# Head 0's keys and values spread over 14 slots, four low parts moved from GpSimd to VectorE, and the last two output tiles taken row tile by row tile

## The chip, the cores and the metric

The kernel runs on the 8 cores of one Trainium2 chip. There is no traffic between cores: each core computes 256 of the 2048 output rows by itself. The metric is the device time in microseconds of the slowest core. TensorE is called PE below, VectorE DVE, ScalarE ACT, GpSimd POOL; SP is the engine that issues the DMAs.

## What is computed

One decoder layer on x (2048 tokens, 1024 channels, float32), with three token mixers that read one normalised input:

```
h = rmsnorm(x, norm_g); proj = h @ w_in
a: u = a_val * sigmoid(a_gate); u = causal_conv31(u) + b; u = silu(layernorm(u))
   y_a = (u * silu(a_z)) @ w_a_out
b: per head of 4: o = (softmax(q1 k1) - lam * softmax(q2 k2)) v, causal
   y_b = (rmsnorm(o, subln_g) * 0.8 * silu(b_z)) @ w_b_out
c: y_c = (c_b * causal_conv3(c_c * c_x) * silu(c_z)) @ w_c_out
x = x + (sum of sigmoid(gate_i) * y_i) @ w_o;  out = rmsnorm(x, final_g)
```

## The kernel before

Every matmul operand is split in two: a high part, which ACT copies with rounding (fp32r), and a low part, the rest, which POOL or DVE gets by a subtraction. A product is then three matmuls (high by high, high by low, low by high). Weights come as 88 tiles of 128x1024 float32 (512 KB each): 8 tiles for keys and values, then 80 tiles, one for each *slot* s = 0 to 79. A weight tile goes through a raw load by SP into one of four raw buffers (`load_raw`, L564 to L569), the high part on ACT (`split_hi`, L935), the low part (`split_lo`, on POOL as four instructions at L1186, on DVE as one at L1269), and the matmuls of its slot on PE.

`PART1` is the first stage: each core makes keys and values of all 2048 tokens and stores them to its own DRAM (`kd`, `vd`), with slots 0 to 11 between. The second stage is a loop over slots FIRST = 12 to 79, written out by hand on each engine (from L642 on SP, L881 on PE, L1132 on ACT, L1225 on POOL, L1696 on DVE). A slot 12 to 51 is one `project` group of 24 matmuls (L727). Slots 52 to 71 mix the branches (L745), and slots 72 to 79 (FIN_AT = 72) are the output tiles i = 0 to 7 of `final_tile` (L848 to L866), each with 12 matmuls of 128x512 (L861): 6 for each of the two row tiles t.

Attention runs beside the slots: 20 units, five for each head, one every second slot from slot 16 (`scores`, L768 and L769; maximum on DVE, L1447 or L1450; exponential on ACT, L1047). Unit 0 reads key chunk 1, unit 1 chunk 2, unit 2 chunk 3, unit 3 chunk 0 (`CHUNK_ORDER` = 1, 2, 3, 0). The products with the values start at slot 30. A head's keys or values are four loads of 512 KB each (L589, L596), all on SP's one queue.

What sets the order on SP: at slot s it first issues the raw load of weight tile s + 4, which waits until the low part of tile s is done (then its raw buffer is free), then the loads of keys and values that the slot has. Before the first slot SP waits for all stores of keys and values:

```
for b in range(2):
    sp.wait_ge(v_stored[b], 16 * NT * HALVES // 2)
sp.wait_ge(group_done, KV_DONE)
for s in range(FIRST, SLOTS):
    if KV_TILES + s + RAW < TILES:
        load_raw(KV_TILES + s + RAW)
    if s - FIRST < NCHUNK:
        load_keys(0, CHUNK_ORDER[s - FIRST])
    elif s - FIRST < 2 * NCHUNK:
        load_values(0, CHUNK_ORDER[s - FIRST - NCHUNK])
```

So head 0's keys go out at slots 12 to 15 and its values at slots 16 to 19. The keys of head 1 follow at slots 17, 19, 21 and 25, each behind a unit of head 0; its values from slot 31 on.

ACT and DVE work in program order too. At slot s ACT empties the group of slot s - 1, makes the high part of tile s + 2, and then takes the unit's exponential, the selection of queries (L1036) and steps of branch a's layer norm. DVE at slot s takes the group of slot s - 1, the unit's maximum, and the low part of tile s + 2 if that is its own. The layer norm's variance has a matmul of its own on PE between slots 16 and 17 (`ln_var_group`, L839), which waits for a reduction on DVE (L1741). At slot 72 DVE takes the last mixing step (`mix_b(7)`, L1622 and L1625), then a low part if it has one there, then the low parts of the merged activations (`merged_lo`, L1629).

After the matmuls of `final_tile`, DVE adds the residual for each half of each row tile (L1762), ACT sums squares (L1101), and DVE, POOL and DVE norm the rows (to L1774), which SP stores.

Of the kernel before, what the change touches and what calls it, by code (L numbers as in the profile page):

```python
# [18 lines left out]
NT = ROWS // P  # L19
# [5 lines left out]
NCHUNK = SEQ // CHUNK  # L25
KT = D // P
# [71 lines left out]
CHUNK_ORDER = (1, 2, 3, 0)  # L98
# [7 lines left out]
KV_TILES = H + KT // 2  # L106
# [8 lines left out]
FIN_AT = YB_AT + M_OUT // 2  # L115
SLOTS = FIN_AT + KT
# [11 lines left out]
FIRST = sum(FILL)  # L128
# [13 lines left out]
def lo_on_pool(w):  # L142

    s = w - KV_TILES
    if s < 0:
        return s % 2 == 0
    if s < FIRST + AHEAD or s >= POOL_TO:
        return s < POOL_TO or s % 2 == 0
    if s - 3 >= MIX_AT:
        return s % 2 != 1  # L150
    return OWN[s - 3][0] not in ("ga", "gb")
# [43 lines left out]
FIRST_UNIT_SLOT = FIRST + 4  # L195
# [7 lines left out]
TURN_LAGS = ((4, 6, 8, 9, 10),) * (H - 2) + ((4, 6, 7, 8, 9), (3, 4, 5, 6, 7))  # L203
PV_LAGS = ((6, 8, 10, 11, 12),) * (H - 2) + ((6, 8, 9, 10, 11), (4, 5, 6, 7, 8))
O_LAGS = tuple(lags[-1] for lags in PV_LAGS)
SELECT_AT = [FIRST + 3] + [UNIT_SLOT[HEAD_UNITS * h + 3] for h in range(H - 1)]

CONV_FROM = TICK["own", 1] + 2
# [11 lines left out]
def units_at(s):  # L220
    return [k for k in range(UNITS) if UNIT_SLOT[k] == s]
# [6 lines left out]
def o_stage_at(s, after):  # L228
    return [h for h in range(H) if HEAD_END[h] + O_LAGS[h] + after == s]


def of_head_at(s, lags):
    return [(h, i) for h in range(H) for i in range(HEAD_UNITS) if HEAD_END[h] + lags[h][i] == s]
# [88 lines left out]
def build(nc, x_rows, x_t, x_halo, x_halo_t, w_stream, cols, final_g, lam_v, masks_in, out, kd, vd):  # L322
    with ExitStack() as ctx:
# [169 lines left out]
        def split_slot(w):  # L493

            if w < KV_TILES:
                return WKV[:, w, :, :]
            s = w - KV_TILES
            k = weight_place(s)
            return WKV[:, KV_TILES - 1, :, :] if k == W_SLOTS - 1 else Wp[:, k, :, :]
# [48 lines left out]
        def _(sp):  # L548
# [13 lines left out]
            def load_raw(w):  # L562
                if w < KV_TILES:
                    sp.dma_start(raw(w), w_stream[w, :, :]).then_inc(kv_loaded[w], 16)  # L564
                    return

                before = w - RAW if w >= KV_TILES + RAW else w - KV_TILES
                sp.wait_ge(w_lo[before % 2], before // 2 + 1)
                sp.dma_start(raw(w), w_stream[w, :, :]).then_inc(w_loaded[w % RAW], 16)  # L569
# [15 lines left out]
            def load_keys(h, j):  # L585
                if h > 0:

                    sp.wait_ge(qk_done, HEAD_UNITS * (h - 1) + LAST_OF_CHUNK[j] + 1)
                sp.dma_start(KM[:, :, j * CHUNK:(j + 1) * CHUNK].bitcast(F32),  # L589
                             kd[h, :, :, j * CHUNK:(j + 1) * CHUNK]).then_inc(k_loaded[j], 16)  # L590

            def load_values(h, j):
                if h > 0:

                    sp.wait_ge(pv_done, HEAD_UNITS * (h - 1) + LAST_OF_CHUNK[j] + 1)
                sp.dma_start(VM[:, 4 * j:4 * j + 4, :, :].bitcast(F32),  # L596
                             vd[h, :, 4 * j:4 * j + 4, :, :]).then_inc(v_loaded[j], 16)
# [44 lines left out]
            for s in range(FIRST, SLOTS):  # L642
                if KV_TILES + s + RAW < TILES:
                    load_raw(KV_TILES + s + RAW)
                if s - FIRST < NCHUNK:
                    load_keys(0, CHUNK_ORDER[s - FIRST])
                elif s - FIRST < 2 * NCHUNK:
                    load_values(0, CHUNK_ORDER[s - FIRST - NCHUNK])
                for k in units_at(s - 1):
                    h, i = divmod(k, HEAD_UNITS)  # L650
                    for j in CHUNK_ORDER:
                        if h + 1 < H and LAST_OF_CHUNK[j] == i:
                            load_keys(h + 1, j)
                for h, i in of_head_at(s - 1, PV_LAGS):
                    for j in CHUNK_ORDER:
                        if h + 1 < H and LAST_OF_CHUNK[j] == i:
                            load_values(h + 1, j)
                if s == RES_AT:

                    sp.wait_ge(turned, UNITS)  # L660
                    for t in range(NT):
                        first = HALF_OF[t] * HALF
                        sp.dma_start(XRES[:, t, :], x_rows[first:first + P, :]).then_inc(res_loaded, 16)
                    sp.dma_start(FFULL, final_g[0:1, :].to_broadcast([P, D])).then_inc(f_loaded, 16)
# [8 lines left out]
        def _(pe):  # L673
# [3 lines left out]
            def weight_ready(w):  # L677
                pe.wait_ge(w_lo[w % 2], w // 2 + 1)
# [93 lines left out]
            def turn(h, i):  # L772
                u = HEAD_UNITS * h + i
                w = UNIT_COLS[i][1]
                pe.wait_ge(combined, u + 1)

                wait(pe, at_lo, u)
                if u == 0:

                    pe.transpose(TB[:, CHUNK - P:], identf[:, :], identf[:, :])  # L780
                for b in range(w // P):
                    mm = pe.transpose(TB[:, b * P:(b + 1) * P], probs(u, 0)[:, b * P:(b + 1) * P], identf[:, :])  # L782
                mm.then_inc(turned, 1)
# [61 lines left out]
                    mm = pe.transpose(LN_SUMS[:, t * P:(t + 1) * P], lnst[:, 4, t:t + 1].to_broadcast([P, P]), identf[:, :])  # L845
                mm.then_inc(ln_summed, 1)

            def final_tile(i):  # L848
                W = split_slot(KV_TILES + FIN_AT + i)
                if i == 0:  # L850
                    pe.wait_ge(exp_done, UNITS)
                pe.wait_ge(mt_lo, i + 1)
                for t in range(NT):
                    rows = slice(t * P, (t + 1) * P)
                    if i < KT - 1:
                        order = [(ml, wl_, half) for ml, wl_ in ((0, 0), (0, 1), (1, 0)) for half in range(2)]
                    else:

                        order = [(ml, wl_, half) for half in range(2) for ml, wl_ in ((0, 0), (0, 1), (1, 0))]
                    for ml, wl_, half in order:  # L860
                        mm = pe.matmul(FIN[t][half], MT[:, ml, i, rows], W[:, wl_, half * CHUNK:(half + 1) * CHUNK],  # L861
                                       start=(i == 0 and ml == 0 and wl_ == 0), stop=(i == KT - 1 and ml == 1))
                        if i == KT - 1 and ml == 1:
                            mm.then_inc(fin_done, 1)
                if i < KT - 1:
                    mm.then_inc(fin_tile, 1)  # L866

            pe.wait_ge(const_pool, 5)
# [12 lines left out]
            for s in range(FIRST, SLOTS):  # L881
                for u in of_head_at(s, TURN_LAGS):
                    turn(*u)
                for k in units_at(s):
                    scores(k)
                for u in of_head_at(s, PV_LAGS):
                    times_v(*u)
                for h in o_stage_at(s, 2):
                    sum_squares(h)
                for h in o_stage_at(s, 4):  # L890
                    spread_o(h)
                if s < MIX_AT:
                    own_group(s)
                elif s < YB_AT:
                    weight_ready(KV_TILES + s)
                    m, k = divmod(s - MIX_AT, 2)
                    if k == 0:
                        project(GROUP["gc", m], s, P)
                    else:
                        if m == 0:  # L900
                            pe.wait_ge(zc_lo, H)
                            pe.wait_ge(za_lo, 1)
                        y_group(GROUP["yc", m], s, ZC, 0)
                        y_group(GROUP["ya", m], s, ZA, KB * P)
                elif s < FIN_AT:
                    weight_ready(KV_TILES + s)
                    if s == YB_AT:
                        pe.wait_ge(zb_lo, H)
                    for i in range(2):
                        y_group(GROUP["yb", 2 * (s - YB_AT) + i], s, ZB, i * KB * P)  # L910
                else:
                    weight_ready(KV_TILES + s)
                    final_tile(s - FIN_AT)
                if s == LN_MEAN_AT - 1:
                    ln_mean_group()
                if s == LN_VAR_AT - 1:
                    ln_var_group()
                if s == LN_SPREAD_AT - 1:
                    ln_spread_group()

        @block.scalar
        def _(act):
# [209 lines left out]
            for s in range(FIRST, SLOTS):  # L1132
# [14 lines left out]
                for h in heads_at(s, 0):  # L1147
                    weight_exp(h)
                if s in SELECT_AT:
                    late_selected(SELECT_AT.index(s))  # L1150
                for u in of_head_at(s, SCALE_LAGS):
# [101 lines left out]
        def _(dve):  # L1253
# [442 lines left out]
            for s in range(FIRST, SLOTS):  # L1696
# [31 lines left out]
                for h in o_stage_at(s, 2):  # L1728
                    o_var(h)
                if s in SELECT_AT:  # L1730
                    early_selected(SELECT_AT.index(s))
                if s <= MIX_AT and OWN[s - 1][0] == "cx":
# [168 lines left out]
```

## Time and profile before

| | us |
|---|---|
| median of 3 runs | 518.77 (516.87, 518.77, 522.35) |
| the profiled execution | 517.66 |
| its span on the slowest core (core 2) | 515.6 |
| spans of cores 0 to 7 | 514.1, 514.3, 515.6, 511.2, 508.1, 514.3, 508.7, 513.8 |
| PE busy, of the span | 471.7 (91%) |

The profile is of one execution. Its times count from the start of the span; the span is 2.06 us shorter than the device time of the same execution. In a timeline a line has the start, the duration, the engine, the line of the kernel, the operation, what it writes and reads, and the count; in brackets stands how long the engine had been idle before it, and what ended that. "DMA share" is the mean busy share of the core's 16 DMA engines.

### The profile page before, as it was taken

What the parts mean: (1) busy time and instruction counts of PE and PEld (TensorE: products, weight loads), DVE (VectorE), ACT (ScalarE), POOL (GpSimd) and SP (SyncE); (2) the same over time, 40 slices, a digit from 0 to 9 for tenths busy, and PEclk for the clock granted to TensorE, in tenths of its full rate; (3) what the DMA queues carried; (4) which work ended last, traced back from release to release, by engine and by line L of the source; (5) the groups of instructions that cost most, each with busy time, mean ns of one, the idle gap of its engine ahead of it and who ended that gap; (6) DMA issues with size and microseconds to landing.
All of it is one profiled execution on the core that took longest, in us unless ns stands there. A gap on an engine that the chain in (4) does not pass through costs nothing.

```text
span 515.6 us, 9043 instructions; the slowest of 8 cores (508.1 to 515.6 us)
## 1 busy us (share of the span) xinstructions
PE 471.7 (91%) x3338; PEld 443.3 (86%) x3338; DVE 333.8 (65%) x740; ACT 241.6 (47%) x468; POOL 195.1 (38%) x267
## 2 busy tenths in 40 slices
PE   0699999999999999999978699999979998999994
PEld 0688899998989899998977699899979998999973
DVE  0846447667676777643444578878878788755945
ACT  3644223333222423313746587748647756444442
POOL 3450403214040323024834403969850122546550
PEclk9999999999999999999989999999999999999997
DMA  8999885775949477434899666766855554444722
GB/s 227 336 256 262 238 202 170 154 235 138 248 95 228 131 181 229 123 83 123 195 277 299 168 208 203 283 187 204 289 189 197 185 183 142 146 163 163 283 86 81
DMA packets 43302, 100.40 MB, mean 195 GB/s; under 512 B 4031, under 2 KB 20799, under 8 KB 43259
## 3 DMA queue, kind: packets, MB, share of 16 engines
q1 hardware_dynamic: 43259, 99.83, 65.4%
q8 instruction: 26, 0.43, 0.3%
q14 instruction: 17, 0.14, 0.1%
HBM read 81.99 MB, written 17.83 MB: 194 GB/s over the span
## 4 chain that ended last, share of the span: by engine, by line
PE 63%; DVE 13%; DMA 8%; ACT 7%; POOL 4%; issue 4%; SPq 1%; DVEq 0%; ACTq 0%; POOLq 0%
PE PJ L727 17%; PE PJ L703 17%; PE PJ L716 16%; DMA Wraw<-w_stream 6%; PE PJ L745 5%; POOL Wp L1186 2%; DMA PB<-x_t 2%; PE SC L861 2%; ACT PB L1047 2%; POOL WKV L1186 1%; DVE negm L1447 1%; DVE Wp L1269 1%; ACT WKV L935 1%; PE TB L782 1%; ACT Wp L935 1%
## 5 line engine op out<-in xcount | busy, mean ns | idle before, releaser
L1186 POOL TENSOR_TENSOR Wp<-Wraw,Wp 128x256 fp32r<-128x256 f32 x148 | 111.9, 788 | 133.5 <-ACT Wp L935 133.4
L727 PE MATMUL PJ<-hT,Wp 128*128 128x256 f32 (+2 forms) x1032 | 137.3, 291 | 1.9 <-POOL Wp L1186 1.2
L727 PEld LDWEIGHTS PJ<-hT,Wp 128*128 128x128 f32 x1032 | 133.1, 191 | 3.5 <-POOL Wp L1186 1.4
L703 PE MATMUL PJ<-hT,WKV 128*128 128x256 f32 x768 | 94.3, 284 | 6.4 <-DVE hT L1330 4.7
L703 PEld LDWEIGHTS PJ<-hT,WKV 128*128 128x128 f32 x768 | 93.1, 191 | 7.6 <-issue 5.5
L716 PE MATMUL PJ<-WKV,hT 128*128 128x512 f32 x384 | 91.2, 396 | 0.0
L716 PEld LDWEIGHTS PJ<-WKV,hT 128*128 128x128 f32 x384 | 71.6, 188 | 16.1
L935 ACT ACTIVATE Wp<-Wraw 128x1024 fp32r<-128x1024 f32 x57 | 60.3, 1057 | 19.9 <-PE PJ L745 9.3
L1186 POOL TENSOR_TENSOR WKV<-Wraw,WKV 128x256 fp32r<-128x256 f32 x64 | 49.2, 800 | 35.6 <-ACT WKV L935 35.6
L727 PE MATMUL PJ<-hT,WKV 128*128 128x256 f32 (+1 forms) x408 | 54.4, 291 | 2.0 <-POOL WKV L1186 2.0
L727 PEld LDWEIGHTS PJ<-hT,WKV 128*128 128x128 f32 x408 | 51.7, 194 | 2.4 <-POOL WKV L1186 2.4
L1415 DVE SCALAR_TENSOR_TENSOR ACCS<-UA,col,ACCS 128x256 f32<-128x256 f32 x116 | 53.3, 514 | 0.0
L1193 POOL TENSOR_TENSOR xst<-xst,nhalf 128x1 f32<-128x1 f32 x16 | 9.6, 603 | 104.2 <-DVE xst L1276 104.2
L972 ACT ACTIVATE GT<-PJ 128x256 fp32r<-128x256 f32 x32 | 12.3, 383 | 73.8 <-PE PJ L703 73.8
L1269 DVE TENSOR_TENSOR Wp<-Wraw,Wp 128x1024 fp32r<-128x1024 f32 x20 | 25.4, 1270 | 19.4 <-ACT Wp L935 19.4
L1047 ACT ACTIVATE PB<-SC,negm 128x512 f32<-128x512 f32 (+1 forms) x48 | 27.3, 576 | 22.5 <-DVE negm L1447 15.7
L935 ACT ACTIVATE WKV<-Wraw 128x1024 fp32r<-128x1024 f32 x27 | 28.3, 1056 | 19.9 <-DMA Wraw<-w_stream 10.8
L1342 DVE TENSOR_TENSOR PB<-PJ,PB 128x512 fp32r<-128x512 f32 x16 | 11.1, 692 | 39.5 <-ACT PB L976 39.5
L976 ACT ACTIVATE PB<-PJ 128x512 fp32r<-128x512 f32 x16 | 9.5, 596 | 57.8 <-PE PJ L716 57.8
L1342 DVE TENSOR_TENSOR GT<-PJ,GT 128x256 fp32r<-128x256 f32 x32 | 13.5, 423 | 23.2 <-ACT GT L972 22.7
L745 PE MATMUL PJ<-WKV,Wp 128*128 128x256 f32 x216 | 27.5, 285 | 0.8 <-issue 0.8
L1298 DVE SCALAR_TENSOR_TENSOR PB<-PB,col,TB 128x256 f32<-128x256 f32 x64 | 25.9, 475 | 2.5 <-DMA PB<-x_t 2.5
(190 smaller groups left out, 624.1 us busy)
## 6 DMA issues: line engine op xcount, KB each, us to landing
Wraw<-w_stream SPq DMA_DIRECT2D x84, 512.0 KB, 5.1
PB<-x_rows SPq DMA_DIRECT2D x18, 512.0 KB, 8.9
PB<-x_t SPq DMA_DIRECT2D x16, 512.0 KB, 11.1
keys<-GT SPq DMA_DIRECT2D x64, 128.0 KB, 3.3
values<-PB SPq DMA_DIRECT2D x16, 512.0 KB, 4.9
WKV<-keys SPq DMA_DIRECT2D x16, 512.0 KB, 7.5
WKV<-values SPq DMA_DIRECT2D x16, 512.0 KB, 6.7
out<-PB SPq DMA_DIRECT2D x4, 256.0 KB, 2.1
```

What stands on the lines that cost most here:

```text
L703: mm = pe.matmul(pj(r)[:, 0:HALF], WKV[:, h, 1 if q == 2 else 0, k * P:(k + 1) * P], token_blocks(hT[:, 1 if q == 1 else 0, k, :], f), sta ...
L716: mm = pe.matmul(pj(r)[:, :], hT[:, 1 if q == 2 else 0, k, at:at + P], WKV[:, w, 1 if q == 1 else 0, k % 2 * CHUNK:(k % 2 + 1) * CHUNK], s ...
L727: mm = pe.matmul(pj(r)[:, 0:NT * n], W[:, 1 if q == 2 else 0, k * P:(k + 1) * P], own_tokens(hT[:, 1 if q == 1 else 0, k, :], n), start=(k ...
L745: mm = pe.matmul(pj(r)[:, 0:ROWS], W[:, 1 if q == 2 else 0, off + k * P:off + (k + 1) * P], z[:, 1 if q == 1 else 0, k, :], start=(k == 0 ...
L935: act.activation(split_slot(w)[:, 0, :], raw(w), ACT.Copy).then_inc(w_hi, 1)
L972: act.activation(k_out(i)[:, 0, :].bitcast(F32R), pj(r)[:, 0:HALF], ACT.Copy).then_inc(kv_hi, 1)
L1047: a = act.activation(probs(k, m)[:, cols_], SC[:, m, cols_], ACT.Exp, bias=negm[:, h % 2, g, m:m + 1], accum_out=lsum[:, h % 2, g, m:m + 1])
L1186: a = pool.tensor_tensor(split_slot(w)[:, 1, cols_], raw(w)[:, cols_], split_slot(w)[:, 0, cols_].bitcast(F32), ALU.subtract)
L1269: dve.tensor_tensor(split_slot(w)[:, 1, :], raw(w), split_slot(w)[:, 0, :].bitcast(F32), ALU.subtract).then_inc(w_lo[w % 2], 1)
L1298: dve.scalar_tensor_tensor(out=x_raw(f)[:, k, :], in0=x_raw(f)[:, k, :], scalar=col[:, COL_NG + k:COL_NG + k + 1], in1=TB[:, 0:HALF], op0= ...
L1342: dve.tensor_tensor(lo.bitcast(F32R), src, hi, ALU.subtract).then_inc(pj_free[r % PJS], 1)
L1415: a = dve.scalar_tensor_tensor(out=acc, in0=src, scalar=col[:, n:n + 1], in1=acc, op0=ALU.mult, op1=ALU.add)
```

## The change

Three edits:

- `lo_on_pool` sends the low part of tile 12 (the first of the second stage) and those of tiles 74, 76 and 78 (of the output tiles) to DVE. Tiles 73, 75, 77 and 79 were DVE's already. That is four tiles, 16 instructions on POOL against 4 on DVE.
- Head 0's keys are loaded at slots 12, 14, 16, 18 in place of 12 to 15, its values at slots 20, 22, 24, 26 in place of 16 to 19.
- The output tiles 6 and 7 (slots 78 and 79) are taken at slot 78 together: row tile 0 of both, then row tile 1 of both. Both weights are waited for at the start.

```diff
@@ lo_on_pool
     if s < 0:
         return s % 2 == 0
+    if s >= FIN_AT + 2 or s == FIRST:
+        return False
     if s < FIRST + AHEAD or s >= POOL_TO:
         return s < POOL_TO or s % 2 == 0
@@
+KEYS_AT = [FIRST, FIRST + 2, FIRST + 4, FIRST + 6]
+VALUES_AT = [FIRST_UNIT_SLOT + 4 + 2 * j for j in range(NCHUNK)]
@@ block.sync
-                if s - FIRST < NCHUNK:
-                    load_keys(0, CHUNK_ORDER[s - FIRST])
-                elif s - FIRST < 2 * NCHUNK:
-                    load_values(0, CHUNK_ORDER[s - FIRST - NCHUNK])
+                if s in KEYS_AT:
+                    load_keys(0, CHUNK_ORDER[KEYS_AT.index(s)])
+                if s in VALUES_AT:
+                    load_values(0, CHUNK_ORDER[VALUES_AT.index(s)])
@@ block.tensor
-            def final_tile(i):
+            def final_tile(i, tiles):
...
-                for t in range(NT):
+                for t in tiles:
...
-                if i < KT - 1:
+                if i < KT - 2:
                     mm.then_inc(fin_tile, 1)
@@
-                else:
+                elif s < SLOTS - 2:
                     weight_ready(KV_TILES + s)
-                    final_tile(s - FIN_AT)
+                    final_tile(s - FIN_AT, range(NT))
+                elif s == SLOTS - 2:
+                    for t in range(NT):
+                        for i in (KT - 2, KT - 1):
+                            if t == 0:
+                                weight_ready(KV_TILES + FIN_AT + i)
+                            final_tile(i, (t,))
```

## Rows read from the trace of the kernel before

**Rows 1.** The page: the span, and the raw weight loads of the whole kernel

```profile
span 515.6 us, 9043 instructions; the slowest of 8 cores (508.1 to 515.6 us)
...
Wraw<-w_stream SPq DMA_DIRECT2D x84, 512.0 KB, 5.1
```

**Rows 2.** Windows: core 2, then core 4 (PE, PEld, DVE, ACT, POOL; clock, DMA, GB/s)

```profile
238.00:300.00 62.00, 51.15 (x376) 49.20 (x375) 30.54 (x48) 36.30 (x71) 32.37 (x45) 0.94 0.77 219
...
238.00:300.00 62.00, 56.10 (x439) 53.95 (x438) 38.07 (x68) 43.32 (x89) 32.41 (x45) 1.00 0.81 247
```

**Rows 3.** Timeline of PE, core 2: slot 12, the variance, slots 17, 24 and 25

```profile
242.12 3.16 PE L727 MATMUL PJ<-hT,WKV 128*128 128x256 f32 x24 [1.20 <-POOL WKV L1186]
...
260.83 0.59 PE L839 MATMUL OS<-onesn,ACCS 128*128 128x1 f32 x4 [2.69 <-DVE ACCS L1741]
261.28 4.62 PE L727 MATMUL PJ<-hT,Wp 128*128 128x256 f32 x24
...
294.74 4.62 PE L727 MATMUL PJ<-hT,WKV 128*128 128x256 f32 x24 [0.80 <-POOL WKV L1186]
299.20 3.03 PE L727 MATMUL PJ<-hT,Wp 128*128 128x256 f32 x24
```

**Rows 4.** Timeline of ACT, core 2: high parts of tiles 12, 17, 19, 22, 24

```profile
238.13 1.06 ACT L935 ACTIVATE WKV<-Wraw 128x1024 fp32r<-128x1024 f32 x1 [5.01 <-PE PJ L716]
...
254.63 1.06 ACT L935 ACTIVATE Wp<-Wraw 128x1024 fp32r<-128x1024 f32 x1 [1.58 <-DMA Wraw<-w_stream]
...
267.73 1.06 ACT L935 ACTIVATE Wp<-Wraw 128x1024 fp32r<-128x1024 f32 x1 [2.74 <-DMA Wraw<-w_stream]
...
279.73 1.06 ACT L935 ACTIVATE Wp<-Wraw 128x1024 fp32r<-128x1024 f32 x1 [2.87 <-DMA Wraw<-w_stream]
...
290.76 1.06 ACT L935 ACTIVATE WKV<-Wraw 128x1024 fp32r<-128x1024 f32 x1 [5.71 <-DMA Wraw<-w_stream]
```

**Rows 5.** DMA issues of 235 to 300 us (KB each, median us to landing)

```profile
Wraw<-w_stream SPq DMA_DIRECT2D x14, 512.0 KB, 13.5
WKV<-keys SPq DMA_DIRECT2D x8, 512.0 KB, 15.0
```

**Rows 6.** Timeline of DVE, then of SP, around the start of slot 12

```profile
239.71 0.69 DVE L1342 TENSOR_TENSOR PB<-PJ,PB 128x512 fp32r<-128x512 f32 x1 [5.86 <-ACT PB L976]
...
240.42 0.36 SPq L582 DMA_DIRECT2D values<-PB  x1
243.62 0.35 SPq L569 DMA_DIRECT2D Wraw<-w_stream  x1
```

**Rows 7.** Timeline of PE, core 4: slots 17 and 25

```profile
258.78 3.12 PE L727 MATMUL PJ<-hT,Wp 128*128 128x256 f32 x24
...
290.02 3.15 PE L727 MATMUL PJ<-hT,Wp 128*128 128x256 f32 x24 [1.09 <-DVE Wp L1269]
```

**Rows 8.** Timelines of PE, POOL, DVE and ACT over the output tiles

```profile
490.50 1.52 PE L861 MATMUL SC<-Wp,WKV 128*128 128x512 f32 x6
...
496.81 1.66 PE L861 MATMUL SC<-Wp,WKV 128*128 128x512 f32 x6 [0.65 <-POOL Wp L1186]
...
507.16 0.84 PE L861 MATMUL OB<-Wp,WKV 128*128 128x512 f32 x3
...
486.76 3.38 POOL L1186 TENSOR_TENSOR Wp<-Wraw,Wp 128x256 fp32r<-128x256 f32 x4 [2.89 <-ACT Wp L935]
...
487.71 1.84 DVE L1629 SCALAR_TENSOR_TENSOR WKV<-GT,WKV 128x256 fp32r<-128x256 f32 x2
489.47 0.41 DVE L1622 SCALAR_TENSOR_TENSOR CT<-GT,PJ 128x256 f32<-128x256 f32 x1
...
490.35 0.41 DVE L1629 SCALAR_TENSOR_TENSOR WKV<-GT,WKV 128x256 fp32r<-128x256 f32 x1
...
491.86 1.23 DVE L1269 TENSOR_TENSOR WKV<-Wraw,WKV 128x1024 fp32r<-128x1024 f32 x1 [0.52 <-ACT WKV L935]
...
508.76 0.63 ACT L1101 ACTIVATE UC<-PB 128x512 f32<-128x512 f32 x1
```

## The prediction

> **What bounds the kernel now.** I read the page first: a span of 515.6 us on the slowest core, and cores between 508.1 and 515.6 [rows 1]. All cores run the same program, so what makes 7.5 us between them is worth finding. The windows by stage show it at once: from 238 to 300 us PE is busy 51.15 us on core 2 and 56.10 us on core 4, at a mean granted clock of 0.94 against 1.00 [rows 2]. That stretch is the beginning of the second stage, slots 12 to 25. The chain of waits and PE's timeline name its places: slot 12 starts at 242.12 behind POOL's low part, the layer norm's variance at 260.83 behind DVE, slot 24 at 294.74 behind POOL, slot 25 at 299.20 [rows 3]; core 4 has reached slot 25 at 290.02 [rows 7]. Behind them stands one thing. ACT makes the high parts, and before those of tiles 17, 19, 22 and 24 it sat idle until the raw weight's DMA landed: at 254.6, 267.7, 279.7 and 290.8 [rows 4]. A raw load lands after 13.5 us (median) here and after 5.1 over the whole kernel [rows 1, 5]. So in this stretch the DMA queue bounds the kernel, through weights that stand in it behind head 0's keys and values. From slot 25 on PE and DVE set the pace: core 2 needs 515.6 - 299.2 = 216.4 us from there, core 4 508.1 - 290.0 = 218.1. A core that arrives 9.2 us earlier gives 1.7 us of it back (0.185 of each).
>
> **The loads (edit two), the main term.** By the code SP issues, behind raw tile 17 and up to raw tile 24: keys 2, raw 18, keys 3, raw 19, keys 0, raw 20, values 1, raw 21, values 2, keys 1 of head 1, raw 22, values 3, raw 23, values 0, keys 2 of head 1, raw 24. These 16 loads landed between 254.6 and 290.8, 2.26 us for each [rows 4]. After the change the same stretch of the queue holds 12: the four loads of values go out behind raw tiles 24, 26, 28 and 30; all keys still come before. So raw tile 24 gains the price of four loads of values. The trace has no row of that price by itself. From above: the mean of all 16, 2.26 us, makes 9.0. From below: if the keys bear all of the slowness, values cost next to nothing, 0. I take the only stretch in which most values of this run land, tile 19 to tile 22 at 267.7 to 279.7: seven loads (keys 0, raw 20, values 1, raw 21, values 2, keys, raw 22) in 12.0 us, 1.7 each [rows 4]; four make 6.8.
>
> The Trainium skill (HBM Reference, Specifications) gives a core about 358 GB/s while its neighbour streams too. By that, 512 KB cost an estimated 1.46 us, four loads of values 5.9, and all 16 loads would have taken 23 us. The 36.2 us of this trace disagree, so something in the queue costs more than its bytes; with 5.9 in place of 6.8 the forecast below would be 0.7 us later.
>
> SP also starts later (edit one, below) by 0.7 us. Raw tile 24 then lands at 290.8 - 6.8 + 0.7 = 284.7. From its high part to slot 25 ACT, POOL and DVE work through a fixed string (exponential, selection, norm, the high part of 25, its low part): 290.76 to 299.20, 8.4 us [rows 3, 4]. So slot 25 comes at 293.1, 6.1 us earlier. Two checks from other sides. PE by itself: of 62 us it is idle 10.85, and slots 17 and 24 take 4.62 us each where slot 25 takes 3.03 (3.2 in all) [rows 2, 3]. Core 4 has no such long slot and a clock of 1.00, core 2 0.94: part of core 2's stretch was granted the lower level, 1.2 GHz, and slot 17 came behind an idle PE (2.69 us) [rows 2, 3, 7]. Of these 14.0 us what lies up to slot 17 stays, 1.2 + 2.7 + 1.6; the other 8.5 are the most that can go: slot 25 not before 290.7 + 0.7. At core 4's pace, 31.24 us from slot 17 to 25 [rows 7], core 2 would be there at 261.28 + 0.7 + 1.6 + 31.24 = 294.8. The forecast lies between. At the ends of the price, slot 25 comes at 291.4 (PE's own bound) or at 299.9.
>
> What the values wait for is not near: the first product with them is at slot 30, and their loads go out by slot 26. What is late next is the string behind the high parts, and from slot 25 on DVE. So 0.185 of the 6.1 is given back, 1.1. Term: -5.0 us, from -6.5 to +0.7.
>
> **Low part of tile 12 (edit one).** Its high part ends at 238.13 + 1.06 = 239.19 [rows 4]. POOL's four instructions end when slot 12 starts, 242.12, 1.20 behind PE [rows 3]. DVE needs 1.23 (the row of tile 75's low part [rows 8]) and ends at 240.4, before slot 11 does (242.12 - 1.20 = 240.9). So that wait goes. Nothing of it reaches the end: PE then stands longer before the variance at 260.83, which waited 2.69 us for DVE [rows 3], and DVE for ACT, which had waited for raw tile 17 at 254.6; in front of that raw load the queue is the same as before. What it costs: in DVE's order the low part comes ahead of the last values' evacuation, which began at 239.71 and would begin at 240.4 [rows 6]. SP stores these values (240.42) and waits for the store before the first load of the second stage (243.62) [rows 6]. So the whole queue starts 0.7 us later, which is in the sum above.
>
> **Low parts of tiles 74, 76, 78 (edit one).** Slot 76 waited 0.65 us for POOL [rows 8]. On DVE the low part of tile 76 follows that of 75 (491.86, 1.23), so it is done near 494.3 and the wait goes: -0.65. But DVE takes that of tile 74 at slot 72, behind the last mixing step, which began at 489.47 and ended before the next instruction at 490.35; 1.23 later is 491.6, and slot 74 started at 490.50 [rows 8]. Without cover that is a stall of 1.1 us, and the edit costs 0.5. The cover: while POOL made tile 74's low part (486.76 to 490.14), two of DVE's merging instructions took 1.84 us; with POOL at rest one takes 0.41 [rows 8]. With POOL's work gone they take 0.8, DVE is 1.0 earlier, and tile 74's low part is done at 490.6, 0.1 late. I take -0.5, between +0.5 and -0.65.
>
> By the rule of the Trainium skill (SBUF — State Buffer, Who interferes with whom) a DVE instruction with two SBUF inputs and a GpSimd one that reads SBUF block each other fully, for a whole instruction. Held for one POOL part each (3.38 / 4 = 0.85) the two merges would have lost 1.7 and not the 1.0 shown; the low part of 74 would then be in time and the term -0.65. It also speaks against the move, as DVE's low parts have two such inputs; POOL has no split left behind tile 72 to be blocked.
>
> **Row tile by row tile (edit three).** The number of matmuls stays. PE's last three end at 507.16 + 0.84 = 508.0, the addition takes some 0.7, and the last square began at 508.76 [rows 8]: it followed almost at once. That row tile 0 is ready earlier moves the squares in front of it, not it. Tile 79 is now needed 6 matmuls into slot 78; its high part waits for slot 76 as before, and its low part has been DVE's all along. Term: 0, at best -0.1; if tile 79 came late, +0.5.
>
> **Sum.** -5.0 - 0.5 + 0 = -5.5 us against the profiled execution's own 517.66: 512.2. The median of the runs is 518.77, 1.1 above that execution, so against the median this is 6.6 us or 1.3% earlier. About 1% (5.2 us, so below 513.6 or above 524.0) is what a measurement of this kernel can tell from no change.
>
> **Rivals.**
>
> *The transfers are only displaced* (chance 0.24). Up to slot 26 both kernels issue the same loads, 15 raw and 12 of keys and values. If the queue is never empty, tile 30 lands as late as before, and tiles 25 to 30 now stand behind values. For it: the landing rule above counts loads, and the share of DMA time is already 0.77 [rows 2]. Against it: 0.77 leaves 14 of 62 us, and with 0.81 core 4 was 9.2 us earlier. Then slot 25 gains the 6 us and gives most of it back by slot 30; with 4 to 6 of it gone the time is 515 to 517.7.
>
> *It goes further* (0.05). With fewer loads in flight on all cores raw tile 17 lands earlier too, the 2.69 us before the variance shrink and slot 17 keeps the full clock: up to 4.3 us more, 508.
>
> *Head 0's last keys come too late* (0.07), the case on the slower side. Keys 0 now go out at SP's slot 18, behind raw tile 22, which waits for tile 18's low part; they went out at slot 15 before. Tile 17's high part then ends near 256.4 (254.63 + 1.06 + 0.7), and POOL makes the low parts of 17 and 18 one behind the other, 3.4 us each [rows 4, 8]: 263. At the median of 15.0 us [rows 5] the keys land at 278. Unit 3 wants them three slots (3.0 each) and two units ahead of slot 25 at 293.1, near 282. From there each microsecond is one of PE's. It decides against the change when they land after 287.5 and have eaten the 5.5 us of the sum, 24.5 us behind their issue; at twice the median, 293, the time is 517.66 + 5.5 = 523.2. Against it: the queue before them holds fewer loads than it did.
>
> **How the numbers follow.** My forecast has 0.64: 512.2, and by the bounds of its terms 508 to 515. The whole range reaches to the rivals: 507 holds half of the case that goes further, 518 the displaced transfers; the late keys are left out. Faster by over 1%: 0.64, less 0.09 for the part of it that ends above 513.6, and the further case's 0.05: 0.60. Within 1%: the displaced case's 0.24, that 0.09 and 0.01 of late keys that are late by little: 0.34. Slower by over 1%: the other 0.06 of late keys.
>
> **What would show it.** Right: slot 12 follows slot 11 without a wait; ACT's high part of tile 24 comes at 284 to 286 and its idle time for raw tiles 17, 19, 22 and 24 falls from 12.9 us (1.58, 2.74, 2.87 and 5.71 [rows 4]) to under 7; slot 25 starts near 293 and slot 24 takes 3.1 us and not 4.6; the variance still waits some 3 us; slot 76 has no wait. Wrong: raw loads of tiles 25 to 30 that land after 10 us or more with ACT waiting for them (displaced); unit 2 or 3 of head 0 waiting for keys (late); slot 25 at 298 or later (the values were never the price); a wait at slot 74 of 1 us (no cover).

## The result and the profile after

| kernel | median of its runs, us | ratio to before, 95% interval |
|---|---|---|
| before | 518.92 | 1 |
| after | 513.53 | 0.9886 [0.9852, 0.9921] |

The kernel is 1.1% faster. The forecast was 512.2 us and 1.3%, with a range of 507 to 518. The profiled execution took 512.96 us against 517.66 before, 4.7 us less where the sum said 5.5. All ratios in this document leave out executions in which cores of one die ran at a lower granted clock (for the kernel after one of four, 523.1 us), while the medians hold every execution.

The page of the kernel after has the span, the whole kernel's raw loads, and the largest shares of the chain of work that ended last:

```profile
span 511.2 us, 9034 instructions; the slowest of 8 cores (507.0 to 511.2 us)
...
PE PJ L732 19%; PE PJ L708 17%; PE PJ L721 16%; PE PJ L750 5%; PE SC L866 2%; DMA Wraw<-w_stream 2%; DMA PB<-x_t 2%; POOL WKV L1198 2%; DVE negm L1459 2%; ACT PB L1059 2%; ACT WKV L947 1%; PE TB L787 1%; PE TB L866 1%; DVE Wp L1281 1%; DVE QF L1440 1%
...
Wraw<-w_stream SPq DMA_DIRECT2D x84, 512.0 KB, 5.7
```

The slowest core is now core 5, and the cores lie 4.2 us apart where they lay 7.5 apart [rows 1]. So two things have to be compared: what became of core 2, and why core 5 is last. The windows from 238 to 300 us, core 2 and then core 5 (PE, PEld, DVE, ACT, POOL; granted clock, DMA share, GB/s):

```profile
238.00:300.00 62.00, 56.23 (x431) 54.24 (x430) 37.74 (x68) 42.10 (x83) 30.60 (x41) 0.97 0.83 224
...
238.00:300.00 62.00, 55.43 (x414) 53.76 (x413) 35.89 (x66) 40.90 (x82) 30.61 (x41) 0.94 0.79 221
```

PE of core 2 is busy 5.1 us more in this stretch than it was [rows 2]. Its timeline says where (slot 12, unit 0, the variance, slots 17, 24 and 25):

```profile
241.00 3.03 PE L732 MATMUL PJ<-hT,WKV 128*128 128x256 f32 x24
...
255.37 0.69 PE L773 MATMUL SC<-WKV,hT 128*128 128x512 f32 x1 [2.21 <-DMA WKV<-keys]
...
262.84 0.58 PE L844 MATMUL OS<-onesn,ACCS 128*128 128x1 f32 x4 [1.89 <-DVE ACCS L1753]
263.28 3.12 PE L732 MATMUL PJ<-hT,Wp 128*128 128x256 f32 x24
...
288.85 3.03 PE L732 MATMUL PJ<-hT,WKV 128*128 128x256 f32 x24
292.20 3.14 PE L732 MATMUL PJ<-hT,Wp 128*128 128x256 f32 x24 [0.32 <-DVE Wp L1281]
```

Against [rows 3], slot 12 has lost its wait, slot 17 comes 2.0 us later, behind a new wait of unit 0 for its keys, and slot 25 comes 7.0 us earlier. So the stretch from slot 17 to slot 25 became 9.0 us shorter (37.9 to 28.9), and what lies ahead of it longer. ACT's high parts on core 2 show what moved (tiles 16, 17, 19, 22, 24 and 26; against [rows 4]):

```profile
250.26 1.06 ACT L947 ACTIVATE Wp<-Wraw 128x1024 fp32r<-128x1024 f32 x1 [2.88 <-DMA Wraw<-w_stream]
...
256.62 1.06 ACT L947 ACTIVATE Wp<-Wraw 128x1024 fp32r<-128x1024 f32 x1 [2.92 <-DMA Wraw<-w_stream]
...
266.01 1.06 ACT L947 ACTIVATE Wp<-Wraw 128x1024 fp32r<-128x1024 f32 x1
...
275.00 1.08 ACT L947 ACTIVATE Wp<-Wraw 128x1024 fp32r<-128x1024 f32 x1
...
282.18 1.06 ACT L947 ACTIVATE WKV<-Wraw 128x1024 fp32r<-128x1024 f32 x1
...
292.62 1.06 ACT L947 ACTIVATE Wp<-Wraw 128x1024 fp32r<-128x1024 f32 x1 [1.37 <-DMA Wraw<-w_stream]
```

Of the four waits for raw tiles 17, 19, 22 and 24, 12.9 us in all, one of 2.92 us is left, the first. Tile 24 (282.18) no longer waits for its load at all. The kernel before had a fifth such wait on core 2, for raw tile 18, and that one is gone too:

```profile
262.23 1.06 ACT L935 ACTIVATE WKV<-Wraw 128x1024 fp32r<-128x1024 f32 x1 [4.90 <-DMA Wraw<-w_stream]
```

A new one has come ahead of them: tile 16, the first load of the second stage, waits 2.88 us, and did not wait before. Behind tile 24 the loads take longer to land than before. The DMA issues of core 2, first from 235 to 300 us [rows 5], then from 300 to 330 us (KB each, median us to landing):

```profile
Wraw<-w_stream SPq DMA_DIRECT2D x17, 512.0 KB, 9.1
WKV<-keys SPq DMA_DIRECT2D x9, 512.0 KB, 10.8
WKV<-values SPq DMA_DIRECT2D x4, 512.0 KB, 11.2
...
Wraw<-w_stream SPq DMA_DIRECT2D x7, 512.0 KB, 7.8
WKV<-keys SPq DMA_DIRECT2D x3, 512.0 KB, 11.4
WKV<-values SPq DMA_DIRECT2D x2, 512.0 KB, 8.7
```

In the kernel before, the last three rows read 4.8, 6.1 and 6.2 us. ACT's waits for raw tiles behind slot 25 (1.37 us for tile 26, 1.13 for tile 30) are small beside the 14.9 us taken away.

Why core 5 is last stands in the chain that ended last on it (start, duration, engine, what, in order of time):

```profile
241.14 3.50 DMA values<-PB
...
245.88 10.39 DMA Wraw<-w_stream
...
258.61 1.93 DVE QF L1440 x2
260.53 1.84 DVE ACCS L1753
...
263.49 5.34 PE PJ L732 x24
```

These are the store of the last values, the load of raw tile 17, which took 10.39 us, DVE's selection of queries (L1440) and its reduction for the layer norm's variance (L1753), and slot 17. PE idled 3.85 us before the variance and then ran slot 17 in 5.47 us. In that slot's window the granted clock was 0.50, the lower of the two levels, 1.2 GHz. From there to slot 25 (294.11) core 5 needs 30.8 us, no more than core 4 did before [rows 7]. What is left over lies ahead of slot 17.

### The profile page after: what moved, and what is told of

Read it like the earlier page. It is cut to its first block, busy times and chain, and to the rows that moved or that the text cites. A ratio compares the mean times of both kernels' runs of the same rounds, so it can differ in the third digit from the quotient of the medians.

```text
span 511.2 us, 9034 instructions; the slowest of 8 cores (507.0 to 511.2 us)
## 1 busy us (share of the span) xinstructions
PE 472.1 (92%) x3338; PEld 444.9 (87%) x3338; DVE 336.0 (66%) x744; ACT 242.5 (47%) x468; POOL 183.2 (36%) x251
## 4 chain that ended last, share of the span: by engine, by line
PE 67%; DVE 15%; ACT 7%; DMA 5%; issue 4%; POOL 2%; SPq 1%; DVEq 0%; ACTq 0%
PE PJ L732 19%; PE PJ L708 17%; PE PJ L721 16%; PE PJ L750 5%; PE SC L866 2%; DMA Wraw<-w_stream 2%; DMA PB<-x_t 2%; POOL WKV L1198 2%; DVE negm L1459 2%; ACT PB L1059 2%; ACT WKV L947 1%; PE TB L787 1%; PE TB L866 1%; DVE Wp L1281 1%; DVE QF L1440 1%
## 5 line engine op out<-in xcount | busy, mean ns | idle before, releaser
L1198 POOL TENSOR_TENSOR Wp<-Wraw,Wp 128x256 fp32r<-128x256 f32 x140 | 104.6, 779 | 141.7 <-ACT Wp L947 141.6
L732 PE MATMUL PJ<-hT,Wp 128*128 128x256 f32 (+2 forms) x1032 | 139.1, 293 | 0.7 <-DVE ost L1562 0.4
L732 PEld LDWEIGHTS PJ<-hT,Wp 128*128 128x128 f32 x1032 | 135.1, 193 | 2.1 <-DVE Wp L1281 0.5
L732 PE MATMUL PJ<-hT,WKV 128*128 128x256 f32 (+1 forms) x408 | 52.7, 285 | 0.8 <-POOL WKV L1198 0.8
L1198 POOL TENSOR_TENSOR WKV<-Wraw,WKV 128x256 fp32r<-128x256 f32 x56 | 44.5, 826 | 18.2 <-ACT WKV L947 18.2
L1281 DVE TENSOR_TENSOR Wp<-Wraw,Wp 128x1024 fp32r<-128x1024 f32 x22 | 27.5, 1250 | 9.6 <-ACT Wp L947 9.6
L1354 DVE TENSOR_TENSOR PB<-PJ,PB 128x512 fp32r<-128x512 f32 x16 | 11.0, 690 | 33.6 <-ACT PB L988 33.6
L1354 DVE TENSOR_TENSOR GT<-PJ,GT 128x256 fp32r<-128x256 f32 x32 | 13.5, 421 | 23.3 <-ACT GT L984 22.7
```

Of the source, the lines that this page charges most:

```text
L732: mm = pe.matmul(pj(r)[:, 0:NT * n], W[:, 1 if q == 2 else 0, k * P:(k + 1) * P], own_tokens(hT[:, 1 if q == 1 else 0, k, :], n), start=(k ...
L1198: a = pool.tensor_tensor(split_slot(w)[:, 1, cols_], raw(w)[:, cols_], split_slot(w)[:, 0, cols_].bitcast(F32), ALU.subtract)
L1281: dve.tensor_tensor(split_slot(w)[:, 1, :], raw(w), split_slot(w)[:, 0, :].bitcast(F32), ALU.subtract).then_inc(w_lo[w % 2], 1)
L1354: dve.tensor_tensor(lo.bitcast(F32R), src, hi, ALU.subtract).then_inc(pj_free[r % PJS], 1)
```

## The experiments

All ratios are to the kernel before, timed on the same chip. The runs e1 to e4, e5 to e7 and f1 to f4 were on three different chips, so a comparison between these groups goes by their ratios. Below, "slot 17" and "slot 25" are the starts of these slots in PE's timeline, as the mean over the eight cores of the one profiled execution of each kernel. In the seven kernels with the same work ahead of slot 17 and the same loads up to raw tile 17 (before, e1, e2, e3, f3, e5, f1) the mean of slot 17 still lies between 259.9 and 261.9 us, so a difference of 1 or 2 us in it is no more than a hint.

| kernel | what it is | median, us | ratio, 95% interval | slot 17 | slot 25 |
|---|---|---|---|---|---|
| before | | | 1 | 260.8 | 294.9 |
| after | all three edits | 513.53 | 0.9886 [0.9852, 0.9921] | 261.9 | 291.7 |
| e1_loads | edit two alone | 514.60 | 0.9894 [0.9874, 0.9915] | 261.9 | 291.9 |
| e2_values | the values' part of edit two | 512.83 | 0.9860 [0.9842, 0.9879] | 259.9 | 289.8 |
| e3_keys | the keys' part of edit two | 522.36 | 1.0053 [1.0032, 1.0073] | 260.4 | 296.5 |
| e4_lows | edit one alone | 520.35 | 0.9996 [0.9975, 1.0017] | 261.3 | 297.5 |
| f3_rows | edit three alone | 520.33 | 1.0001 [0.9974, 1.0028] | 260.5 | 294.9 |
| e5_no12 | after, tile 12 on POOL | 513.21 | 0.9863 [0.9836, 0.9889] | 260.9 | 290.3 |
| f1_keys_packed | e5, keys at 12 to 15 | 512.66 | 0.9850 [0.9821, 0.9879] | 260.6 | 290.5 |
| e6_key1_early | after, first keys early | 511.48 | 0.9832 [0.9805, 0.9859] | 258.4 | 288.0 |
| e7_keys_early | after, all keys early | 514.60 | 0.9891 [0.9856, 0.9926] | 261.2 | 291.1 |
| f4_key1_no12 | e6, tile 12 on POOL | 509.12 | 0.9786 [0.9759, 0.9814] | 258.9 | 287.8 |
| f2_key1_packed | f4, other keys at 13 to 15 | 509.31 | 0.9781 [0.9757, 0.9805] | 258.6 | 287.5 |

### Which edit is the gain: e1_loads, e2_values, e3_keys, e4_lows, f3_rows

Each undoes the other edits. For the values and the keys:

```diff
 # e2_values
-KEYS_AT = [FIRST, FIRST + 2, FIRST + 4, FIRST + 6]
+KEYS_AT = [FIRST + j for j in range(NCHUNK)]
 # e3_keys
-VALUES_AT = [FIRST_UNIT_SLOT + 4 + 2 * j for j in range(NCHUNK)]
+VALUES_AT = [FIRST + NCHUNK + j for j in range(NCHUNK)]
```

> The kernel before with the second edit alone: head 0's keys at slots 12, 14, 16, 18, its values at 20, 22, 24, 26. My theory (values behind raw tile 24 free the queue; the low part of tile 12 on DVE only costs the queue 0.7 to 1.3 us of start): the whole gain of slots 17 to 25 comes, slot 25 starts at 290 to 292.5 on the cores, slot 17 some 1 us earlier than in the changed kernel, unit 0 waits under 1.5 us for its keys; the tail keeps the wait at slot 76 (0.65 us, 0.9 of time). Time 0.988 to 0.990 of before, like the changed kernel. Rival (the low parts make a good part of the change): 0.993 or more.

> The kernel before with the values of head 0 alone moved, to slots 20, 22, 24, 26; the keys stay at slots 12 to 15. My theory, by the price of 1.7 us for each of four loads of values: raw tile 24 lands 6.8 us earlier, slot 25 near 293, time 0.989 to 0.991 of before, as good as moving both. Rival (the spread of the keys is what lets the raw tiles 18 to 21 through): ACT still waits several us for raw tiles 18 and 19 as before, slot 25 at 295 or later, time 0.993 to 0.997.

> The kernel before with the keys of head 0 alone moved, to slots 12, 14, 16, 18; the values stay at slots 16 to 19. My theory: as many loads stand in front of raw tile 24 as before, it lands near 290 and the time is within 0.4% of before (0.996 to 1.001). Rival (the keys are the dear loads, and what counts is that raw tiles 18 to 20 no longer stand behind two of them): slot 17 to 20 run without waits, time 0.991 to 0.994.

> The kernel before with the first edit alone: the low parts of tiles 12, 74, 76, 78 on DVE. My theory: slot 12 follows slot 11 without its wait of 1.2 us, but the last store of values and with it the first load of the second stage come 0.7 to 1.3 us later, which the whole stretch up to slot 25 then shows; the wait at slot 76 goes (0.9 us). Sum 0: time 0.998 to 1.002 of before, slot 25 0.7 to 1.3 us later than before. Rival (the 1.2 us of slot 12 are kept): slot 25 earlier, time 0.996.

> The kernel before with the third edit alone: output tiles 6 and 7 taken row tile by row tile. My theory: no effect, 0.998 to 1.002 of before; row tile 0 is squared some 2 us earlier, the last square still starts some 0.8 us behind the last matmul, and from slot 78 to the last output store the time is the same within 0.1 us. Rival (the four squares and additions in a row were a queue at the end): 1 to 2 us less from slot 78 to the end, 0.996 to 0.998.

Edit two alone gives 0.9894, edits one and three nothing that the interval can tell from 1. Inside edit two the values' later loads give the whole gain (0.9860), more than the expected 0.989 to 0.991. The wait that they remove is in every profile. With the values at slots 16 to 19 (before, e3, e4, f3) ACT waits for raw tile 24 on every core, 0.70 to 10.45 us. In the nine kernels with late values it does so on 2 of 72 cores (e6: 2.52 and 2.64 us).

The keys' spread alone came out slower, not the same: that expectation missed. PE's timeline of core 0 of e3_keys shows a place with a price:

```profile
294.84 0.58 PE L770 MATMUL SC<-WKV,hT 128*128 128x256 f32 x1 [7.23 <-ACT PB L1049]
```

PE stands 7.23 us for an exponential of ACT, and ACT for raw tile 24. In ACT's timeline of the same core:

```profile
292.40 1.06 ACT L937 ACTIVATE WKV<-Wraw 128x1024 fp32r<-128x1024 f32 x1 [10.45 <-DMA Wraw<-w_stream]
```

With the values still at slots 16 to 19, spreading the keys leaves just as many loads between raw tile 17 and raw tile 24, and the high part of tile 24 comes at 292.40 (290.76 on core 2 before [rows 4]). The spread takes nothing out of the congested stretch; the late values do. By the order of issue it even moves two loads to the end of the stretch: from raw tile 20 to raw tile 24 there are 12 and not 10. Over the eight cores ACT waits 4.45 to 10.45 us for raw tile 24, and 3.36 to 6.06 before. That this makes the 0.5% is likely, but no run separates it.

### What tile 12's move costs: e5_no12

```diff
-    if s >= FIN_AT + 2 or s == FIRST:
+    if s >= FIN_AT + 2:
```

> The changed kernel with the low part of tile 12 back on POOL (tiles 74, 76, 78 stay on DVE). My theory: the last values are stored 0.7 us earlier, the queue starts earlier by that, unit 0's wait for its keys shrinks from 1.4 to 2.5 us to under 1, slot 17 comes 0.7 to 1.5 us earlier and all behind it: 0.1 to 0.3% faster than the changed kernel, 0.985 to 0.988 of before. Rival (the 1.2 us of slot 12 count): slot 17 no earlier, and the time as the changed kernel's or 0.2% above it.

The ratio is inside the expectation, but the time alone does not settle it: 0.9863 against 0.9886 is 0.23%, and the intervals overlap. The trace says more. DVE of core 2 in the kernel after:

```profile
239.45 1.23 DVE L1281 TENSOR_TENSOR WKV<-Wraw,WKV 128x1024 fp32r<-128x1024 f32 x1 [5.37 <-ACT WKV L947]
240.59 0.68 DVE L1354 TENSOR_TENSOR PB<-PJ,PB 128x512 fp32r<-128x512 f32 x1
```

and SP behind it, the store of the last values and the first loads of the second stage:

```profile
241.30 0.36 SPq L587 DMA_DIRECT2D values<-PB  x1
244.94 0.35 SPq L574 DMA_DIRECT2D Wraw<-w_stream  x1
245.33 0.58 SPq L594 DMA_DIRECT2D WKV<-keys  x1
```

The copy of the last values out of PSUM (L1354), their store and the first load come 0.88, 0.88 and 1.32 us later than in [rows 6]. Over the eight cores the first load comes 6.84 us behind slot 11's start in the mean, and 5.80 before. That load is raw tile 16, and in the kernel after ACT waits for it on every core, 0.89 to 2.88 us; in e5_no12 it waits at most 0.37. Head 0's first keys are the second load of the queue, and unit 0 needs them: it waited for them on 15 of the 16 cores of the two kernels that move tile 12 and leave the keys behind the stores (after: 0.68 to 2.49 us; e4_lows: 0.20 to 1.52), and on 9 of 56 in the seven that don't move it (0.17 to 1.85; none in the kernel before).

### First keys ahead of the last stores: e6_key1_early, e7_keys_early

```diff
@@ block.sync, the loop over the first stage
+                if item == ("kv", HALVES - 1, H + 1):
+                    for b in range(K_OUT):
+                        sp.wait_ge(k_stored[b], 16 * 2 * H * HALVES // K_OUT)
+                    sp.wait_ge(group_done, GROUP["kv", HALVES - 1, 1] + 1)
+                    for j in CHUNK_ORDER[:1]:
+                        load_keys(0, j)
                 if i > 0 and PART1[i - 1][0] == "kv":
                     store_kv(*PART1[i - 1][1:])
...
-            for b in range(K_OUT):
-                sp.wait_ge(k_stored[b], 16 * 2 * H * HALVES // K_OUT)
@@
-KEYS_AT = [FIRST, FIRST + 2, FIRST + 4, FIRST + 6]
+KEYS_AT = [FIRST + 2, FIRST + 4, FIRST + 6]
@@
-                    load_keys(0, CHUNK_ORDER[KEYS_AT.index(s)])
+                    load_keys(0, CHUNK_ORDER[1 + KEYS_AT.index(s)])
```

The keys are all stored before the last values are, so their first load can go out ahead of the last two stores of values. e7_keys_early does the same with all four.

> The changed kernel with head 0's first key load (chunk 1) issued ahead of the last two stores of values, at the last value groups of the first stage, where the keys are all stored and the two key weights that it overwrites are used up. My theory: unit 0 does not wait, raw tile 17 stands behind one load (raw 16) and not two, lands by 252, the variance waits under 2 us, slot 17 starts near 258 in place of 258 to 263: 3 us or more earlier, of which 0.8 reach the end, time 0.980 to 0.984 of before. Rival (raw tile 17 is late for another reason than the keys in front of it, or the early keys hold up the stores of values): slot 17 as in the changed kernel, time 0.987 to 0.992.

> As the run before, with all four key loads of head 0 issued there, none in slots 12 to 18. My theory: 2 MB go through a queue that is under half busy, and slots 12 to 19 have raw tiles and head 1's first keys alone; no wait for raw tiles up to 24, slot 25 between 284 and 288, time 0.974 to 0.981 of before. Rival (the loads are in the way of the last two stores of values, which everything waits for): the first raw load of the second stage comes 3 us or more later than 244.9, and the gain is lost, 0.986 or more.

One load early gains: 0.9832 against 0.9886, and in the pair f2 against f1 below, on one chip, 0.9781 against 0.9850 with intervals apart. No core waits for keys, and slot 17 comes some 3.5 us earlier than in the kernel after. Four early lose it again (0.9891): that expectation fell, and its rival stood. SP of core 0 in e7_keys_early:

```profile
240.75 0.36 SPq L587 DMA_DIRECT2D values<-PB  x1
248.00 12.72 SPq L574 DMA_DIRECT2D Wraw<-w_stream  x6
```

The first raw load goes out 7.25 us behind the last store, on four of the cores between 247.5 and 250.5, because that load waits for the stores, and these now stand behind four loads: the last store lands 7.2 us after its issue, 3.0 in the kernel before (core 0 of both).

### Is there more in it: f1_keys_packed, f4_key1_no12, f2_key1_packed

These combine the edits above: f1 is e5 with keys at slots 12 to 15, f4 is e6 with tile 12 on POOL, f2 is f4 with the other keys at slots 13 to 15.

> The changed kernel with the keys of head 0 back at slots 12 to 15 and the low part of tile 12 back on POOL; the values stay late, tiles 74, 76, 78 stay on DVE. My theory after the first seven runs (late values are the gain, the spread of the keys costs, the early low part of tile 12 costs): the late values' 0.986 less the wait at slot 76 (0.9 us), so 0.983 to 0.985 of before. Rival (the spread of the keys costs nothing, the two runs differed by chance): as the changed kernel with tile 12 on POOL, 0.986 or more.

> The changed kernel with the first key load early, as in the run that had this, and the low part of tile 12 back on POOL. My theory: slot 12 waits 1.2 us again, the queue starts some 0.7 to 1 us earlier; with no key in front of raw tile 17 the variance no longer hangs on the queue's start alone, so the two cancel: 0.981 to 0.985 of before, within 0.2% of the run with tile 12 on DVE. Rival (the queue's start is still what slot 17 waits for): 0.3% faster than that run, 0.980 or less.

> As the run before, with head 0's first key load issued ahead of the last two stores of values and the other three at slots 13 to 15. My theory: slot 17 comes 1.5 to 2.5 us earlier than without (one load less in front of raw tile 17), time 0.978 to 0.982 of before. Rival (what the first key gains, the three keys behind it take back): 0.983 or more.

f2 came as expected. f1's 0.9850 lies at the edge of its theory, and the interval holds the rival's 0.986 too, so it decides nothing. For f4 the expectation that the two cancel fell, and its rival stood: 0.9786, against 0.9832 with tile 12 on DVE. On core 6, its slowest, PE's timeline has (variance, slot 17, slot 25):

```profile
258.72 0.58 PE L848 MATMUL OS<-onesn,ACCS 128*128 128x1 f32 x4 [1.21 <-DVE ACCS L1757]
259.16 3.12 PE L736 MATMUL PJ<-hT,Wp 128*128 128x256 f32 x24
...
288.06 3.13 PE L736 MATMUL PJ<-hT,Wp 128*128 128x256 f32 x24 [0.32 <-DVE Wp L1285]
```

The variance waits 1.21 to 1.23 us on every core of f4 (1.21 to 3.31 before, 1.83 to 3.85 after), unit 0 waits for keys on none, and slot 25 lies between 286.8 and 288.9 on all of them. In e6 it lies between 285.8 and 290.2: there some cores reach slot 17 sooner, without the wait at slot 12, but others come later, and the latest core sets the time. What is late there is raw tile 16, the first load behind the stores: ACT waits for it on every core of e6, 0.69 to 4.06 us, and at most 0.66 in f4. On the four cores of e6 with the longest of these waits (2.33 to 4.06) the variance waits 2.45 to 2.58 us, on the others 1.22 to 1.60, and raw tile 17 keeps no core waiting. The means of slot 17 (258.4 and 258.9) don't show this. The windows of that core:

```profile
238.00:300.00 62.00, 57.98 (x460) 56.22 (x459) 38.42 (x69) 44.69 (x90) 33.35 (x45) 1.00 0.88 229
```

The clock is at its full level throughout, and PE idle for 4.0 of 62 us. f2_key1_packed and f4_key1_no12 are equal within their intervals, 2.2% faster than before, and faster than the kernel after. Whether the keys' spread costs anything once the values are late stays open: e1 against e2 says 0.34% worse, f1 against e5 and f2 against f4 0.13% and 0.05%, with overlapping intervals.

## Why the prediction came out as it did

- **The diagnosis held.** Raw weights that stood behind head 0's loads bounded slots 17 to 25. Late values alone give 0.9860, and in the kernel after ACT's waits for raw tiles 18 to 24 are gone on all eight cores.
- **The price of the values was too small.** The term took 1.7 us for each of the four loads, and a high part of tile 24 at 284 to 286. On core 2 raw tile 17 landed at 256.62, 2.0 later than before, and tile 24's high part ran at 282.18 without waiting. From the one to the other there were 36.1 us before and are at most 25.6, so on this core the four loads took some 10.6 us or more with them, 2.6 each, above the upper bound of 2.26. Over the eight cores the landings of the two tiles lay 32.7 us apart in the mean and now lie 22.3 apart, 2.6 for each of the four again. The Trainium skill (HBM Reference, Specifications) would make it an estimated 1.46; this trace disagrees with that by more than it does with the 1.7.
- **Little of the surplus was worth time.** Slot 25 came at 292.20 on core 2, predicted 293.1: from tile 24's high part to slot 25 it now takes 10.0 us and not 8.4, as PE runs slots 17 to 25 with 0.3 to 0.8 us of gaps between them, in 28.9 us. The working had taken PE's own bound as the early end, 291.4.
- **The step that failed is tile 12's low part.** The sum had the queue start 0.7 us later and let nothing else follow from it. The start moved by 1.0 us in the mean and 1.3 on core 2, and what stands first in that queue was not followed: ACT now waits for raw tile 16 on all eight cores (0.89 to 2.88 us, at most 0.55 before), and unit 0, which the list of signs did not watch (it named units 2 and 3), waits for its keys on seven. Slot 17 came 2.0 us later on core 2 and 1.0 in the mean, but how much of that is tile 12's is open: in e1_loads, which leaves tile 12 on POOL, it came as late. The wait at slot 12 that the edit removed (1.20) was worth nothing at the end, as predicted: e5 and f4, which have it again, are no slower. That taking the move back gains 0.2 to 0.5% is what e5 against after and f4 against e6 point to; each pair's intervals overlap or just touch.
- **The slowest core changed.** The working followed core 2, but the time is that of the core that comes last: slot 25's latest went from 299.2 to 294.1 (core 5), 5.1 us. Core 5 needs 217.1 us from there to its end where core 2 needed 216.4. 5.1 less 0.7 is the 4.4 us of the spans. So it is partly luck that the total came within 1 us of the sum: core 2's slot 25 gained more than the 6.1 forecast (7.0), the latest core's less (5.1).
- **Giving back** was 1.1 us in the working. From slot 25 to the first output tile (slot 72) core 2 needs 187.4 us and needed 185.8, 1.6 more; the mean over the cores rises by 0.8.
- **The tail was slightly underrated.** On core 5, PE at slots 74, 75 and 76:

```profile
487.02 1.52 PE L866 MATMUL SC<-Wp,WKV 128*128 128x512 f32 x6
...
489.74 1.52 PE L866 MATMUL SC<-WKV 128*128 128x512 f32 x6
...
492.46 1.52 PE L866 MATMUL SC<-Wp,WKV 128*128 128x512 f32 x6
```

and DVE at the merges and tile 74's low part are:

```profile
483.64 0.75 DVE L1641 SCALAR_TENSOR_TENSOR WKV<-GT,WKV 128x256 fp32r<-128x256 f32 x2
...
485.11 1.22 DVE L1281 TENSOR_TENSOR Wp<-Wraw,Wp 128x1024 fp32r<-128x1024 f32 x1
```

The cover was there. Two merges take 0.75 us where they took 1.84 beside POOL [rows 8], so tile 74 is ready at 486.3, 0.7 us ahead of slot 74, and no output tile waits. From slot 72 to the end of the span core 5 needs 29.64 us, and 30.6 before; core 2 30.16 and 30.57, with slot 75 a little late. So -0.4 to -1.0 for the -0.5 of the sum. In e4_lows and e5_no12 it is 29.6 to 29.7 on every core, 1.0 less than in most cores before. That edit one as a whole still measured 0.9996 in e4_lows fits a cost of tile 12's move of about this size, but the interval of 0.2% on either side is as wide. By the rule of the Trainium skill (SBUF — State Buffer, Who interferes with whom), held for one whole POOL instruction each, the merges would have lost 1.7 us. They lost 1.1, so a whole instruction each was too much, though tile 74 came in time as by the rule.
- **Row tile by row tile**: 0, as predicted. f3_rows measures 1.0001.
- **The bounds don't add up.** The 508 to 515 given to the forecast do not follow from its terms: the lower bounds (-6.5, -0.65, -0.1) sum to -7.25 us, 510.4, the upper ones (+0.7, +0.5, +0.5) to +1.7, 519.4. The measured time lies inside either.
- **Rivals.** The displaced transfers are there in small: raw loads after 300 us land 3.0 us later than before, and tiles 26 and 30 wait 2.5 us together, but slot 25's gain stays. Head 0's last keys came in time: units 2 and 3 don't wait for them. That it goes further did not happen in this kernel; f4 and f2, with one key load early, show that the room was real (slot 17 in 3.1 us on every core, 509 us).

## What to carry to other kernels

- SP's transfers of 236 to 330 us landed in the order of their issue on every core of the thirteen profiles. In such a queue, sort the loads by when each is wanted: what is used 14 slots later goes out late, and what the first unit waits for can go out ahead of the last stores, as long as it does not hold them up. One load ahead of the stores gained; four held them up.
- A low part that saves an engine a wait can still lose if it sits in front of the instruction whose store opens the next stage's queue. Before counting such a move as free, follow that store to every load behind it.
- Where the time is the slowest core's, work the sum for the latest core after the change, not for the one that was latest before.

## What was not expected of the hardware

- The same queue in the same order lands quite differently from core to core and execution to execution: in the seven kernels with the same loads up to raw tile 17, the variance's wait behind that tile was between 1.2 and 3.8 us. Why was not found.
- Slot 17's 24 matmuls took 3.12 us behind 1.21 us of idle time (f4, core 6) and behind 1.89 (after, core 2), but 4.62 behind 2.69 (before, core 2 [rows 3]) and 5.47 behind 3.85 (after, core 5), there at a granted clock of 0.50 (0.63 over the 4.62 us). So a late load can cost more than the wait for it. The length of the wait alone does not decide that: core 7 of e2_values took 3.12 us behind 2.78.
